# Attention of the first layer by pairs of heads, K stored once, forget gates in the first V product

## The chip, the cores and the metric

One Trainium2 chip runs the same program on 8 cores. Each core has five engines with a queue of their own: TensorE (PE in the profile; its weight loads are PEld), VectorE (DVE), ScalarE (ACT), GpSimd (POOL) and SyncE (SP), which here only starts DMAs. The metric is the device time of the slowest core in microseconds (us), the median of several runs.

## What is computed

A trunk of two layers over 512 tokens of width 1024, in float32. Only the first layer's mixer is touched. Cut to that part:

```python
proj = rmsnorm(h) @ ev_w_in            # q, k, v of 8 forget heads, q, k, v of 8 stick heads, 8 gates
log_f = log_sigmoid(proj[..., c[6]:] + ev_b_f)
# forget heads (8): causal softmax
s = q @ k.T * 64 ** -0.5 + cum[t] - cum[s]          # cum = cumsum(log_f)
o_fox = softmax(where(s_index <= t_index, s)) @ v
# stick-breaking heads (8): strict causal, no softmax
z = q @ k.T * 64 ** -0.5
log_1mb = log_sigmoid(-z)
suffix = reverse_cumsum(log_1mb) - log_1mb
o_sb = exp(log_sigmoid(z) + suffix) @ v
h = h + concat(o_fox, o_sb) @ ev_w_out
# then: SwiGLU feed-forward, a gated per-layer embedding, a sliding-window layer of the same frame, a final norm
```

Heads are 64 wide. The output must be within tolerance of the float32 reference.

## The kernel before

Each core owns 64 tokens and computes layer 0 for 192 queries (its own and the 128 before, KEPT) against a window of 512 keys, so that no core talks to another. Weights stream in as chunks of 1 MB (1024 rows by 256 columns, `in_w`), started by SP in a fixed order into slots; a slot is filled again when its chunk has been split or used. Most chunks are split into a high part (`split_hi`, ACT, L664) and a low part (`split_lo`, DVE, L979), two halves each, for products of three passes: hi*hi, lo*hi, hi*lo. The split parts have buffers of their own (`split_slot`): three in turn by chunk number up to the output projection, then four. `split_hi` waits until TensorE has used the chunk that had the buffer (`used(split_before(n))`).

A float32 matmul that isn't split is two matmul instructions on the chip, and the trace counts them so.

The attention phase runs over 16 heads s, 8 stick-breaking ones first, in groups g of four. Per head:
- `scores0` (L1511, L1515 stick; L1518, L1519 forget): the mask is written into the head's two PSUM banks by a bf16 matmul, then q by k is added. Queries of two heads lie in `q_pair`, 64 partitions each. Keys lie in `k_pad`, once for each head of the pair, with the other head's 64 partitions zero, so that every matmul spans 128 rows.
- stick: ACT takes abs, exp, ln (L715, L717, L719), DVE forms the softplus (`soft`, L1105), ACT and DVE split it (L728, L1108), TensorE adds the suffix sums (`sums0`, L1532), ACT takes the exponential into `weight_t` (L738).
- forget: DVE subtracts the keys' sums and takes row maxima (L1114), ACT takes exp with the row sum (L723), DVE normalises (L1119, L1122), TensorE transposes (`turn0`, L1540), ACT copies to `weight_t` (L738).
- `output0` (L1551): weights by `v_nat`, 128 columns wide, of which the head's own 64 are kept (`o_two`, ACT L743, DVE L1128, which forms the low part).

Between them TensorE does the projections of the next group, as listed in `FILL`: per group four V pieces (L1428 to L1430), two Q pieces (L1473, L1474), two K pieces (L1417 to L1419), and once the gates. The 8 gate columns have a chunk of their own, padded to 256 columns; TensorE makes a piece of it that costs what a K piece does. The very first V is made of unsplit weights (L1490). In the last heads the output projection (`project_out`, L1563, L1564) fills: 18 of its 64 steps (a step is one kt, two matmuls) run before the last head's output. Then follow the other steps, the embedding product and the feed-forward. During the output projection ACT and DVE walk through its 8 tiles m: each takes tile m out, makes a part of the next input, and splits half a chunk of later weights (`OUT_SPLITS`: in the order of the loop half-chunks of the output projection's fourth chunk, the embedding, the first and the second feed-forward chunk).

## Time and profile before

| | |
|---|---|
| median of 3 runs | 546.62 us (546.04 to 547.59) |
| profiled execution | 547.82 us, span of its slowest core 546.1 us |
| spans of the 8 cores | 543.2 to 546.1 us, mean granted clock 0.984 to 0.987 |
| busy: PE, PEld, DVE, ACT, POOL | 513.4, 451.1, 295.7, 263.8, 105.2 us |
| DMA | 114.48 MB, mean 210 GB/s |
| first scores to the first output projection after the last head's output | 39.18 to 218.74 us |

The profiled execution is 1.7 us longer than its own span and 1.2 us longer than the median. The page's rows in 40 slices give the busy share of an engine in tenths; one slice is 13.65 us. Matmuls overlap in the pipeline, so the difference of two starts, not the duration, is what a matmul costs in a stream.

### The profile page before, as it was taken

How to read it: one execution, taken by the hardware profiler on the slowest of the kernel's cores; microseconds unless marked ns; L12 is line 12 of the kernel's file. 1: busy time of each engine (PE TensorE's matmuls, PEld its weight loads, DVE VectorE, ACT ScalarE, POOL GpSimd, SP SyncE). 2: the span in 40 equal slices, each digit the busy share in tenths (PEclk: the TensorE clock that was granted, in tenths of full speed). 3: DMA queues.
4: the chain of work that ended last, by engine and by line, in shares of the span. 5: the costliest groups of instructions: out<-in, count | busy, mean ns of one | idle time of the engine just before them, and what ended most of it. 6: DMA issues, size and time to landing. Idle time of an engine off the chain costs nothing.

```text
span 546.1 us, 9068 instructions; the slowest of 8 cores (543.2 to 546.1 us)
## 1 busy us (share of the span) xinstructions
PE 513.4 (94%) x3678; PEld 451.1 (83%) x3678; DVE 295.7 (54%) x480; ACT 263.8 (48%) x467; POOL 105.2 (19%) x122
## 2 busy tenths in 40 slices
PE   1989989999999998999999999999999989999995
PEld 1878889998969877979999999999888667877354
DVE  1952762546564374788887878755864251111013
ACT  2846734562542354788666666444564243222021
POOL 4030000000000001652445454200556000101000
PEclk9999989999999999999999999999989989999998
DMA  8972443240060021899967576778809999999980
GB/s 204 344 244 83 155 129 105 74 157 1 1 214 19 1 78 77 259 332 338 350 215 268 193 263 200 254 258 258 283 13 325 326 344 340 345 342 344 309 320 19
DMA packets 18376, 114.48 MB, mean 210 GB/s; under 512 B 2448, under 2 KB 3216, under 8 KB 5280
## 3 DMA queue, kind: packets, MB, share of 16 engines
q1 hardware_dynamic: 18336, 113.91, 62.1%
...
## 4 chain that ended last, share of the span: by engine, by line
PE 86%; DVE 6%; issue 3%; DMA 2%; ACT 2%; SPq 0%; POOLq 0%; POOL 0%; DVEq 0%; ACTq 0%
PE ps L1563 23%; PE ps L1574 14%; PE ps L1564 10%; PE ps L1551 4%; PE ps L1490 3%; PE ps L1417 3%; PE ps L1419 3%; PE ps L1418 3%; PE ps L1519 3%; PE ps L1532 2%; PE ps L1473 2%; PE ps L1428 2%; PE ps L1430 2%; PE ps L1429 2%; DMA x_win<-in_x 2%
## 5 line engine op out<-in xcount | busy, mean ns | idle before, releaser
L979 DVE TENSOR_TENSOR w_lo<-w_raw,w_hi 128x1024 fp32r<-128x1024 f32 x108 | 146.4, 1391 | 36.0 <-ACT w_hi L664 35.9
L664 ACT ACTIVATE w_hi<-w_raw 128x1024 fp32r<-128x1024 f32 x108 | 108.4, 1050 | 25.0 <-PE ps L1564 22.2
L1563 PE MATMUL ps<-x_two,w_hi 128*128 128x384 f32 x352 | 100.7, 360 | 1.3 <-issue 1.3
L1564 PE MATMUL ps<-x_two,w_lo 128*128 128x192 f32 x352 | 88.1, 250 | 0.0
L1563 PEld LDWEIGHTS ps<-x_two,w_hi 128*128 128x128 f32 x352 | 66.1, 188 | 2.3 <-issue 2.3
L1564 PEld LDWEIGHTS ps<-x_two,w_lo 128*128 128x128 f32 x352 | 67.2, 191 | 0.0
L1574 PE MATMUL ps<-w_raw,x 128*64 128x256 f32 x416 | 50.0, 381 | 0.2 <-DVE x L1342 0.2
L1563 PE MATMUL ps<-hid_two,w_hi 128*128 128x384 f32 x176 | 50.1, 359 | 0.0
L1564 PE MATMUL ps<-hid_two,w_lo 128*128 128x192 f32 x176 | 44.1, 250 | 0.0
L604 POOL TENSOR_TENSOR g_buf<-g_buf,r_tok 128x384 f32<-128x384 f32 (+1 forms) x22 | 25.6, 1163 | 75.4 <-ACT g_buf L839 38.3
L1574 PEld LDWEIGHTS ps<-w_raw,x 128*64 128x64 f32 x416 | 28.6, 137 | 11.5 <-DVE x L1342 0.6
L897 ACT ACTIVATE y_nat<-ps 128x256 f32<-128x256 f32 x34 | 13.0, 384 | 48.1 <-PE ps L1574 48.1
L594 POOL CAST p_two<-ple_in 128x384 fp32r<-128x384 f32 x1 | 0.5, 511 | 172.9 <-PE ps L1519 172.9
L1564 PEld LDWEIGHTS ps<-hid_two,w_lo 128*128 128x128 f32 x176 | 33.6, 191 | 0.0
L738 ACT ACTIVATE weight_t<-ps 128x768 f32<-128x768 f32 x16 | 12.9, 807 | 42.1 <-PE ps L1532 26.5
L1563 PEld LDWEIGHTS ps<-hid_two,w_hi 128*128 128x128 f32 x176 | 33.0, 188 | 0.0
L1417 PE MATMUL ps<-xw,w_hi 128*128 128x512 f32 x72 | 29.4, 408 | 0.0
L1428 PE MATMUL ps<-w_hi,xw 128*128 128x256 f32 x96 | 28.8, 300 | 0.0
L1419 PE MATMUL ps<-xw,w_hi 128*128 128x512 f32 x72 | 28.3, 394 | 0.0
L1418 PE MATMUL ps<-xw,w_lo 128*128 128x512 f32 x72 | 28.3, 393 | 0.0
L1490 PE MATMUL ps<-w_raw,x_win 128*128 128x256 f32 x64 | 16.8, 428 | 11.5 <-DMA x_win<-in_x 11.5
L1430 PE MATMUL ps<-w_hi,xw 128*128 128x256 f32 x96 | 27.2, 283 | 0.0
...
## 6 DMA issues: line engine op xcount, KB each, us to landing
...
```

Source lines behind the costliest of these rows:

```text
L604: pool.tensor_tensor(g[:, c % 2, :, :], g[:, c % 2, :, :], r_two, ALU.mult).then_inc(gr_done[i], 1)
L664: act.activation(w_hi[split_slot(n)][:, HALF_CHUNK[e]], w_raw[raw_slot(n)][:, HALF_CHUNK[e]], ACT.Copy).then_inc(w_hi_done, 1)
L979: ins = dve.tensor_tensor(w_lo[split_slot(n)][:, cs], w_raw[raw_slot(n)][:, cs], w_hi[split_slot(n)][:, cs].bitcast(F32), ALU.subtract)
L1417: pe.matmul(outp, wh, hi(kt), start=first and a == 0, stop=False, skip_group_check=True)
L1418: pe.matmul(outp, wl, hi(kt), start=False, stop=False, skip_group_check=True)
L1419: ins = pe.matmul(outp, wh, lo(kt), start=False, stop=last and a == len(kts) - 1, skip_group_check=True)
L1428: pe.matmul(outp, hi[:, kt, t0:t0 + width], wh, start=kt == 0, stop=False)
L1430: ins = pe.matmul(outp, lo[:, kt, t0:t0 + width], wh, start=False, stop=kt == KT - 1)
L1490: ins = pe.matmul(ps[:, piece_bank("v", 0, b), 0:CW], x_win[:, kt, b * P:(b + 1) * P], w_raw[0][:, kt * CW:(kt + 1) * CW], start=kt == 0, ...
L1563: pe.matmul(outp, w_hi[split_slot(n)][:, c0:c0 + P], both.rearrange("q e n -> q (e n)"), start=first and a == 0, stop=False, skip_group_ch ...
L1564: ins = pe.matmul(outp[:, 0:KEPT], w_lo[split_slot(n)][:, c0:c0 + P], both[:, 0, :], start=False, stop=last and a == len(kts) - 1, skip_gr ...
L1574: ins = pe.matmul(ps[OWN * side:OWN * (side + 1), bank, 0:width], x(kt), w_raw[raw_slot(n)][:, c0:c0 + width], start=first and a < 2, stop ...
```

## The change

Heads are handled in pairs p (0 to 3 stick, 4 to 7 forget).

- Scores (`scores_of_pair`): both heads' masks first, then for each key block head 0 and head 1 in turn, each as a matmul of 64 rows (its own 64 partitions of `q_pair` and of the new `k_pair`), each into its own two banks. K is kept once, by one DVE instruction of 128 partitions where there were two of 64, and nothing is zeroed.
- Outputs (`output_of_pair`): per key block head 0 and head 1 in turn, each as a matmul of 64 columns, into partitions 0 to 63 and 64 to 127 of one bank. ACT and DVE keep both heads at once: 8 copies of 128 partitions for 16 of 64.
- Gates: their 8 columns are appended to the first V chunk (264 columns, `w_first`, scaled by the same gains); ACT keeps them with V, four transposes turn them. Their padded chunk is gone, with its DMA, its split and its product. All chunk numbers behind it fall by one.
- The first K is projected ahead of the first Q. The order of pieces (`FILL`) is rewritten by pairs: pieces between outputs and the first middle, between the two middles, and behind the second. `soft_hi` and `soft_lo` have two buffers.
- 21 steps of the output projection instead of 18 run ahead of the last output.

```diff
-GROUP_CHUNK = [0, 4, 7, 10]
-GATE_CHUNK = 3
-N_OUT = [13, 62]
-N_EMB = [17, 18]
-N_FFN = [19, 66]
+GROUP_CHUNK = [0, 3, 6, 9]
+FCW = CW + NFOX
+N_OUT = [12, 61]
+N_EMB = [16, 17]
...
-    slots = [n % RAW_A for n in range(N_LATER)] + list(WINDOW_SLOT)
+    slots = [(n - 1) % RAW_A for n in range(N_LATER)] + list(WINDOW_SLOT)
...
+    w_first = at("w_first", [P, KT, FCW], F32, RAW_KB[3])
...
-    k_pad = at("k_pad", [P, 4, 2, SEQ], F32, 160)
+    k_pair = at("k_pair", [P, 4, SEQ], F32, 160)
...
+    soft_hi = [at(f"soft_hi_{i}", [P, 2, 2 * KEPT], F32R, kb) for i, kb in enumerate((S + 11, 168))]
+    soft_lo = [at(f"soft_lo_{i}", [P, 2, 2 * KEPT], F32R, kb) for i, kb in enumerate((S + 14, 171))]
...
+        FILL = [([("qk", 0, 3), ("gate", 0, 0)], [("qk", 0, 2)], [("v", 1, 0)])]
         for g in range(1, 4):
-            FILL[4 * g - 2:4 * g + 2] = [[("v", g, 0), ("qk", g, 0)], [("qk", g, 1), ("v", g, 1)], [("v", g, 2), ("v", g, 3)],
-                                         [("qk", g, 2), ("qk", g, 3)]]
-        PIECES = FIRST + [piece for fill in FILL for piece in fill]
+            FILL.append(([("v", g, 1), ("qk", g, 1)], [("qk", g, 0)], [("v", g, 2)]))
+            FILL.append(([("v", g, 3), ("qk", g, 3)], [("qk", g, 2)], [("v", g + 1, 0)] if g < 3 else []))
+        FILL.append(([], [], []))
...
+            def exponents(s):
+                act.wait_ge(fx_neg, s - 7)
+                for a in range(2):
+                    c = 2 * (s % 2) + a
+                    act.activation(score[s % 2][0:TILE, a, :], score[s % 2][0:TILE, a, :], ACT.Exp, bias=neg_max[0:TILE, c:c + 1],
+                                   accum_out=row_sum[0:TILE, c:c + 1]).then_inc(fx_exp, 1)
...
+            def keep_output(p):
+                act.wait_ge(pv_ready, p + 1)
+                act.activation(o_two[:, (4 + p) % 8, 0, :], ps[:, 1, 0:KEPT], ACT.Copy).then_inc(o_hi_done, 1)
...
+                else:
+                    exponents(s)
+                    keep_output(p - 1)
+                    exponents(s + 1)
+                    keep_values(FILL[p][0])
+                if p == 0:
+                    split_hi(4)
+                elif p % 2 == 0:
+                    split_hi(3 + HL_A * g)
+                    split_hi(4 + HL_A * g)
+                back(s)
...
-                    for half in range(2):
-                        rs = slice(64 * half, 64 * half + 64)
-                        ins = dve.tensor_tensor(k_pad[rs, slot, half, :], ps[rs, bank, :], r_win[rs, :], ALU.mult)
-                    ins.then_inc(qk_done, 1)
+                    dve.tensor_tensor(k_pair[:, slot, :], ps[:, bank, :], r_win[:, :], ALU.mult).then_inc(qk_done, 1)
...
+            def row_maxima(s):
+                f, t = s - 8, 2 * (s % 2)
+                dve.wait_ge(z_ready, s + 1)
+                dve.wait_ge(f_in, 16 * NFOX)
+                for a in range(2):
+                    dve.tensor_tensor_reduce(score[s % 2][0:TILE, a, :], ps[0:TILE, z_bank[s % 2] + a, :], f_keys[0:TILE, f, :],
+                                             1.0, LOWEST, ALU.subtract, ALU.max, row_max[0:TILE, t + a:t + a + 1]).then_inc(fx_max, 1)
+                dve.wait_ge(fx_max, 2 * f + 2)
+                dve.tensor_scalar(neg_max[0:TILE, t:t + 2], row_max[0:TILE, t:t + 2], -1.0, None, ALU.mult).then_inc(fx_neg, 1)
+            def normalize(s):
+                f, t = s - 8, 2 * (s % 2)
+                dve.wait_ge(fx_exp, 2 * f + 2)
+                dve.reciprocal(row_inv[0:TILE, t:t + 2], row_sum[0:TILE, t:t + 2]).then_inc(fx_inv, 1)
+                dve.wait_ge(fx_inv, f + 1)
+                for a in range(2):
+                    ins = dve.tensor_scalar(score[s % 2][0:TILE, a, :], score[s % 2][0:TILE, a, :], row_inv[0:TILE, t + a:t + a + 1], None, ALU.mult)
+                ins.then_inc(fx_norm, 1)
...
+                    row_maxima(s)
+                    row_maxima(s + 1)
+                    normalize(s)
+                    keep_output_lo(p - 1)
+                    normalize(s + 1)
...
             def project_gates(*piece):
-                weights(GATE_CHUNK)
                 emptied(("gate", 0, 0))
-                product(ps[:, piece_bank("gate", 0, 0), :], GATE_CHUNK, lambda kt: kt * CW, lambda kt: xw_hi[:, kt, :],
-                        lambda kt: xw_lo[:, kt, :], range(KT)).then_inc(gate_ready, 1)
-
-            def scores0(s):
-                g, i = divmod(s, 4)
-                slot, half = (2 * g + i // 2) % 4, i % 2
-                pe.wait_ge(qk_done, 4 * g + 2 + 2 * (i // 2))
-                if s >= 2:
-
-                    pe.wait_ge(wt_done, s - 1)
-                bank = z_bank[s % 2]
-                for a in range(2):
-                    if g < 2:
-                        pe.matmul(ps[:, bank + a, 0:2 * KEPT], ident_b[:, :], sb_mask[:, 2 * a:2 * a + 2, :].rearrange("q b n -> q (b n)"),
-                                  start=True, stop=False, skip_group_check=True)
-                        for b in (2 * a, 2 * a + 1):
+                for b in range(KB_):
+                    ins = pe.transpose(ps[0:NFOX, piece_bank("gate", 0, 0), b * P:(b + 1) * P], gate_nat[:, b, :], ident[:, :])
+                ins.then_inc(gate_ready, 1)
+            def scores_of_pair(p):
+                pe.wait_ge(qk_done, 2 * p + 2)
+                if p:
+                    pe.wait_ge(wt_done, 2 * p)
+                for t in range(2):
+                    for a in range(2):
+                        if p < 4:
+                            pe.matmul(ps[:, z_bank[t] + a, 0:2 * KEPT], ident_b[:, :], sb_mask[:, 2 * a:2 * a + 2, :].rearrange("q b n -> q (b n)"),
+                                      start=True, stop=False, skip_group_check=True)
+                        else:
+                            pe.matmul(ps[0:TILE, z_bank[t] + a, :], ident_b[:, 0:TILE], fox_mask[:, a, :], start=True, stop=False, skip_group_check=True)
+                for b in range(KB_ if p < 4 else 2):
+                    for t in range(2):
+                        rows = slice(64 * t, 64 * t + 64)
+                        if p < 4:
                             c0 = first_query(b)
-                            ins = pe.matmul(z_block(s, b, c0), k_pad[:, slot, half, b * P:(b + 1) * P], q_pair[:, slot, c0:KEPT],
+                            ins = pe.matmul(z_block(t, b, c0), k_pair[rows, p % 4, b * P:(b + 1) * P], q_pair[rows, p % 4, c0:KEPT],
                                             start=False, stop=False, skip_group_check=True)
-                    else:
-                        pe.matmul(ps[0:TILE, bank + a, :], ident_b[:, 0:TILE], fox_mask[:, a, :], start=True, stop=False, skip_group_check=True)
-                        ins = pe.matmul(ps[0:TILE, bank + a, :], q_pair[:, slot, a * TILE:(a + 1) * TILE], k_pad[:, slot, half, :],
-                                        start=False, stop=True, skip_group_check=True)
-                ins.then_inc(z_ready, 1)
+                        else:
+                            ins = pe.matmul(ps[0:TILE, z_bank[t] + b, :], q_pair[rows, p % 4, b * TILE:(b + 1) * TILE], k_pair[rows, p % 4, :],
+                                            start=False, stop=True, skip_group_check=True)
+                        if b == (KB_ if p < 4 else 2) - 1:
+                            ins.then_inc(z_ready, 1)
...
-            def output0(s):
-                g, i = divmod(s, 4)
-                pe.wait_ge(wt_done, s + 1)
+            def output_of_pair(p):
+                g = p // 2
+                pe.wait_ge(wt_done, 2 * p + 2)
                 pe.wait_ge(v_done, 4 * g + 4)
-                if s:
-                    pe.wait_ge(o_lo_done, s)
+                if p:
+                    pe.wait_ge(o_lo_done, p)
                 for b in range(KB_):
                     c0 = first_query(b)
-                    ins = pe.matmul(ps[:, 1, c0:KEPT], v_nat[:, g % 2, b, (i // 2) * P:(i // 2 + 1) * P],
-                                    weight_t[s % 2][:, b // 2, (b % 2) * KEPT + c0:(b % 2) * KEPT + KEPT],
-                                    start=b == 0, stop=b == KB_ - 1, skip_group_check=True)
+                    for t in range(2):
+                        v0 = (2 * (p % 2) + t) * HD
+                        ins = pe.matmul(ps[64 * t:64 * t + 64, 1, c0:KEPT], v_nat[:, g % 2, b, v0:v0 + HD],
+                                        weight_t[t][:, b // 2, (b % 2) * KEPT + c0:(b % 2) * KEPT + KEPT],
+                                        start=b == 0, stop=b == KB_ - 1, skip_group_check=True)
                 ins.then_inc(pv_ready, 1)
...
+            for p in range(PAIRS):
+                middle = sums0 if p < 4 else turn0
+                scores_of_pair(p)
+                if p:
+                    output_of_pair(p - 1)
+                for piece in FILL[p][0]:
+                    project[piece[0]](*piece[1:])
+                if p == PAIRS - 1:
+                    project_out(1, EARLY)
+                    project_out(2, EARLY)
+                middle(2 * p)
+                for piece in FILL[p][1]:
+                    project[piece[0]](*piece[1:])
+                if p == PAIRS - 1:
+                    for m in range(3):
+                        project_out(m, LATE[6:7])
+                middle(2 * p + 1)
+                for piece in FILL[p][2]:
+                    project[piece[0]](*piece[1:])
+                if p == PAIRS - 2:
                     project_out(0, EARLY)
-                    project_out(1, EARLY)
-                if s == NHEADS - 1:
-                    project_out(2, EARLY)
-                middle(s)
-                for piece in FILL[s]:
-                    if s % 2 and piece[0] == "v":
-                        project_v(*piece[1:])
-                if s % 2 and s + 1 < NHEADS:
-                    scores0(s + 1)
-                if s:
-                    output0(s - 1)
-            output0(NHEADS - 1)
+            output_of_pair(PAIRS - 1)
```

TensorE, second pair of stick heads. Before: the scores of its first head, the output of the head before, the scores of its second (in the first row of each head's scores stand the waits):

```order
L1511 MATMUL ps<-sb_mask,ident_b 128x384 [waits wt_done,qk_done]
L1515 MATMUL ps<-q_pair,k_pad 128x192 x2
L1511 MATMUL ps<-sb_mask,ident_b 128x384
L1515 MATMUL ps<-q_pair,k_pad 128x192
L1515 MATMUL ps<-q_pair,k_pad 128x128
L1551 MATMUL ps<-weight_t_117,v_nat 128x192 [waits v_done,wt_done]
L1551 MATMUL ps<-weight_t_117,v_nat 128x192 x2
L1551 MATMUL ps<-weight_t_117,v_nat 128x128
L1511 MATMUL ps<-sb_mask,ident_b 128x384 [waits wt_done,qk_done]
L1515 MATMUL ps<-q_pair,k_pad 128x192 x2
```

After, the same place:

```order
L1537 MATMUL ps<-sb_mask,ident_b 128x384 [waits wt_done,qk_done]
L1537 MATMUL ps<-sb_mask,ident_b 128x384 x3
L1546 MATMUL ps<-q_pair,k_pair 128x192 x6
L1546 MATMUL ps<-q_pair,k_pair 128x128 x2
L1585 MATMUL ps<-weight_t_121,v_nat 64x192 [waits v_done,wt_done]
L1585 MATMUL ps<-weight_t_122,v_nat 64x192
L1585 MATMUL ps<-weight_t_121,v_nat 64x192
L1585 MATMUL ps<-weight_t_122,v_nat 64x192
```

Four masks stand together, then eight score matmuls, then the outputs of both heads of the pair before in turn; scores and outputs now wait for both heads' weights of that pair.

ACT, while TensorE makes the tiles m = 1, 2 and then m = 5 of the output projection; `w_hi_N` are the buffers of the high part. Before, the split of the projection's last chunk and, further on, that of the first feed-forward chunk:

```order
L664 ACTIVATE w_hi_72<-w_raw_49 128x1024 [waits delta_ready,slot_in_0]
L792 ACTIVATE low<-ps 128x192 [waits delta_ready]
...
L792 ACTIVATE low<-ps 128x192 [waits h_done,delta_ready]
L669 ACTIVATE x_two<-h,gains 128x192 [waits h_done]
L675 ACTIVATE sq<-h 128x192 [waits sq_step]
L664 ACTIVATE w_hi_71<-w_raw_59 128x1024 [waits delta_ready,slot_in_10]
L792 ACTIVATE low<-ps 128x192 [waits h_done,delta_ready]
```

After:

```order
L669 ACTIVATE w_hi_72<-w_raw_51 128x1024 [waits delta_ready,slot_in_2]
L807 ACTIVATE low<-ps 128x192 [waits delta_ready]
...
L807 ACTIVATE low<-ps 128x192 [waits h_done,delta_ready]
L674 ACTIVATE x_two<-h,gains 128x192 [waits h_done]
L680 ACTIVATE sq<-h 128x192 [waits sq_step]
L669 ACTIVATE w_hi_72<-w_raw_59 128x1024 [waits delta_ready,slot_in_10]
L807 ACTIVATE low<-ps 128x192 [waits h_done,delta_ready]
```

The sequence is the same; what moved is who had the buffer. (`w_first` shifts the names by one: `w_hi_71` before is `w_hi_72` after.) Before, the projection's last chunk and the first feed-forward chunk are split into two different buffers; after, into one and the same. So `delta_ready`, for which the feed-forward split waits, must have reached 8 tiles, where it was 6.

## Rows read from the trace of the kernel before

**Rows 1.** Stages: us; busy PE, PEld, DVE, ACT, POOL; granted clock; DMA share, GB/s.
```profile
39.20:74.10 34.90, 32.57 (x212) 30.07 (x212) 21.06 (x26) 22.68 (x29) 0.00 (x0) 1.00 0.32 114
74.10:78.00 3.90, 3.86 (x13) 3.52 (x14) 2.89 (x6) 1.17 (x2) 0.00 (x0) 0.56 0.79 227
...
134.70:218.70 84.00, 80.61 (x492) 67.48 (x490) 44.59 (x101) 35.58 (x69) 1.52 (x2) 1.00 0.18 63
218.70:237.80 19.10, 17.85 (x124) 17.65 (x124) 16.17 (x25) 15.26 (x36) 14.50 (x14) 1.00 0.89 281
237.80:394.00 156.20, 155.96 (x1094) 154.36 (x1094) 120.68 (x127) 92.90 (x134) 53.54 (x45) 1.00 0.79 268
```

**Rows 2.** Timeline of PE: start, us, line, matmul, in brackets idle before and releaser.
```profile
61.01 0.34 PE L1511 MATMUL ps<-sb_mask,ident_b 128*128 128x384 bf16 x1 [0.99 <-DVE k_pad L1023]
...
62.54 0.65 PE L1551 MATMUL ps<-weight_t,v_nat 128*128 128x192 f32 x3
```

**Rows 3.** The same view: outputs and K pieces, one at the lower clock.
```profile
74.14 2.33 PE L1551 MATMUL ps<-weight_t,v_nat 128*128 128x192 f32 x8 [1.38 <-DVE o_two L1128]
76.11 0.77 PE L1417 MATMUL ps<-xw,w_hi 128*128 128x512 f32 x1
...
82.50 0.25 PE L1532 MATMUL ps<-soft_hi,neg_tri 128*128 128x192 f32 x1
...
99.80 1.41 PE L1551 MATMUL ps<-weight_t,v_nat 128*128 128x192 f32 x8
100.97 0.42 PE L1473 MATMUL ps<-xw,w_hi 128*128 128x384 f32 x1
...
103.31 0.41 PE L1417 MATMUL ps<-xw,w_hi 128*128 128x512 f32 x1
...
108.78 0.25 PE L1532 MATMUL ps<-soft_hi,neg_tri 128*128 128x192 f32 x1
```

**Rows 4.** The same view: a forget head's scores.
```profile
160.25 0.38 PE L1518 MATMUL ps<-fox_mask,ident_b 128*96 128x512 bf16 x1
160.46 1.02 PE L1519 MATMUL ps<-k_pad,q_pair 128*96 128x512 f32 x2
161.32 0.38 PE L1518 MATMUL ps<-fox_mask,ident_b 128*96 128x512 bf16 x1
```

**Rows 5.** The same view: the end of the attention phase and the next idle time.
```profile
216.41 1.43 PE L1551 MATMUL ps<-weight_t,v_nat 128*128 128x192 f32 x8 [0.89 <-DVE o_two L1128]
218.74 0.41 PE L1563 MATMUL ps<-o_two,w_hi 128*128 128x384 f32 x1 [0.90 <-DVE o_two L1128]
...
237.85 0.41 PE L1563 MATMUL ps<-x_two,w_hi 128*128 128x384 f32 x1 [1.26 <-issue]
```

**Rows 6.** The same view, layer 1: matmuls of 64 columns, then of 32 rows.
```profile
429.72 1.90 PE L1574 MATMUL ps<-w_raw,x 128*64 128x256 f32 x16
...
439.32 0.81 PE L1785 MATMUL ps<-swa_mask,ident_b 128*128 128x384 bf16 x4
440.06 3.84 PE L1791 MATMUL ps<-k,q 32*128 32x192 f32 x32
```

**Rows 7.** Groups by line and shape, 0 to 230 us: busy, mean ns of one.
```profile
L738 ACT ACTIVATE weight_t<-ps 128x768 f32<-128x768 f32 x16 | 12.9, 807 | 42.1 <-PE ps L1532 26.5 <-PE ps L1540 15.6
...
L723 ACT ACTIVATE score<-score,small 96x512 f32<-96x512 f32 x16 | 11.4, 714 | 23.3 <-DVE small L1117 23.3
...
L1114 DVE CUSTOM_DVE_ANT_0 score<-ps,f_keys 96x512 f32<-96x512 f32 x16 | 10.3, 679 | 8.0 <-PE ps L1519 7.9
...
L1122 DVE TENSOR_SCALAR score<-score,small 96x512 f32<-96x512 f32 x16 | 7.4, 505 | 0.3
...
L719 ACT ACTIVATE score<-score 128x768 f32<-128x768 f32 x8 | 6.8, 846 | 0.3
```

**Rows 8.** Timelines of ACT and DVE during the output projection.
```profile
230.13 1.05 ACT L664 ACTIVATE w_hi<-w_raw 128x1024 fp32r<-128x1024 f32 x1
...
231.21 1.57 DVE L979 TENSOR_TENSOR w_lo<-w_raw,w_hi 128x1024 fp32r<-128x1024 f32 x1
```

312 lines of the change are left out of this document (140 added, 172 removed).

## The prediction

> **What bounds the kernel now.** I read the table of stages first [rows 1]. From 78 us on TensorE is busy all the time but for gaps that can be counted, its clock is at its upper level nearly everywhere, and but for a short stretch DMA is busy a third of the attention phase or less. ACT is busy 35.6 of 84 us in the forget half, DVE 44.6. So TensorE's own work sets the time of this phase. The timeline of PE, read next, gives its gaps between 39.18 and 218.74 us: 0.99, 1.38, then 3.4 in the forget half (84.0 less 80.6 busy), of which 0.89 and 0.90 stand at its end, 5.8 us in all [rows 1, 2, 3, 5]. Behind the phase comes one gap of 1.26 us at 237.85 and then none up to 394 us [rows 1, 5]. The loads of layer 1's weights are started by layer 0's progress, so what the attention phase gains should reach the end of the kernel whole, unless the seam at 237 us takes some back.
>
> **The change part by part.** T0 is the first output projection behind the last head's output, 218.74 us now.
>
> Do tiles run side by side in float32? Two stretches of layer 1 show it [rows 6]. In the row of 64 columns (two halves of the array in turn) 16 matmul instructions of 256 columns take 1.90 us, the last one's pipeline included. Its last instruction stays 0.38 us in the pipe, so 1.52 us lie between the first start and the last: 8 pairs at 0.216 us, and 0.216 is what one instruction alone costs (two passes of 256 columns at 2.4 GHz are 0.213). That is full overlap. In the row of 32 rows by 128 columns, four groups of eight stand behind one another; 32 instructions of 192 columns would take 31 times 0.160 and 0.32, or 5.3 us, one by one, and took 3.84, though only neighbouring groups could overlap. Both clocks were at the upper level.
>
> Stick scores. A head costs 1.53 us now [rows 2], its neighbour by its parts 1.49 (two masks, six matmuls of 192 columns, two of 128, priced in a moment), a pair 3.0. Then: four masks at 0.161 (0.81 us for four, of which 0.33 is the last one's pipeline, [rows 6]) are 0.64. A head's q by k is six instructions of 192 columns at 0.160 and two of 128 at 0.107, 1.17 us, for both heads at once. Changing to tiles costs about 0.10: the masks of layer 1 start at 439.32, four of them end their columns at 439.96, the tiles start at 440.06 [rows 6]. With the change out of it, 2.01 us. Saved 3.9 us in 4 pairs.
>
> Forget scores. A head costs twice the 1.07 us between its masks [rows 4], a pair 4.28. Then 4 masks at 0.21 (160.25 to 160.46), four instructions of 512 columns at 0.427 for both heads, 0.10 and 0.10: 2.77. Saved 6.1 us in 4 pairs.
>
> Outputs. One costs 1.17 us [rows 3], two 2.34; a pair side by side 1.17 and 0.10, 1.27. Saved 8.6 us in 8 pairs.
>
> Gates. Their product costs what a K piece does, 5.47 us (103.31 to 108.78, [rows 3]); four transposes of 128 columns are estimated at 0.5 from the masks' rate, twice over for float32. Saved 5.0. The first V grows by 8 of 256 columns: 0.4 to 0.5 us lost. Q's last step is shorter than K's two copies, and at the first scores I take 0.2 us lost in sum. The chunk's DMA, its split (2 us of ACT, 2.4 of DVE) and the halved keeping of outputs lie beside TensorE's work and count nothing.
>
> The clock. After the gap of 1.38 us the clock was at 0.56 between 74.1 and 78 us, in part at the level of 1.2 GHz [rows 1]: the output there took 1.97 us for 1.17, the K piece 6.39 for 5.47 [rows 3]. Those 1.7 us go if the gap goes.
>
> Gaps. In pairs, the work between scores and the first middle is an output, a V and a K piece, 9.6 us; the chain through ACT and DVE to it is at most seven ACT steps of 0.85 [rows 7] and one of DVE, about 6.5 us. For a forget head it is row maxima (twice 0.68 and their reads, 1.75), exp (1.8) and normalising (1.2), [rows 7]: with the second head's maxima and exp between, 5 us for the first head and 7 for the second. So no gap is left in pairs 0 to 6 but 0.1. In pair 7 there are no pieces. Counted from its scores: TensorE stands at 7.5 us behind two projections of six steps, the first head is normalised at 7.65; the second transposes are reached at 9.3, the second head is normalised at 9.8; the copy to `weight_t` (0.81, [rows 7]) is now waited for before the one output, 1.05; and the output is kept as now, 0.90. Together 2.8 us with latencies for 5.8: saved 3.0. The three steps that moved ahead of T0 cost 0.85 there.
>
> Up to T0: 3.9 + 6.1 + 8.6 + 5.0 + 1.7 + 3.0 - 0.2 - 0.85 = 27.3 us saved.
>
> Behind T0 the change has a cost that its words don't name. ACT splits the first feed-forward chunk at T0 + 11.39 us now (230.13), DVE follows at once [rows 8], and DVE's row of work has no holes there. Then that split waits for tile 8 of the output projection. TensorE has 43 steps left at T0, 12.26 us at 0.285 (17.85 us busy for 62 steps here, less 0.2 for the last one's pipeline, [rows 1]), and 0.25 to the end of the pipeline, 12.5; ACT would be there at 11.1, since the first tiles come 0.3 earlier. So ACT and DVE slip by 1.4 us, and the feed-forward, which now starts at T0 + 19.11 [rows 5] behind DVE's second `emb` sum, by the wait in the code, starts at T0 + 20.2: 1.1 lost. TensorE, which arrives 0.9 earlier, stands there in two gaps, about 1.4 us before the last embedding product and 1.9 behind it. Gaps of 0.99 and 1.38, 13 us apart, went before the slow clock above, and a single 1.26 did not [rows 1, 5]; with 3.3 us in 4 I expect a slow stretch, at the 1.7 us that the one in rows 3 cost. Sum: 27.3 - 1.1 - 1.7 = 24.5 us. The profiled execution, 547.8, becomes 523.3; the median, 546.6, becomes **522.1 us**.
>
> **Bounds.** Overlap of 64-row tiles is not in the trace, only that of 32 rows: none at all gives back 10.0 and makes 532. A tile change costs 0 to 0.26 (the whole distance from the last mask's start to the first tile): 24 changes, 2.4 less to 3.8 more. The slow stretch costs 0 to 2.5.
>
> **Rivals.** (a) Tiles are strictly served in order. Head 0's two passes then stand ahead of head 1's, and one pass of each group runs alone: 0.16 by 12 and 0.43 by 4, 3.6 us more, 525.7. The row of sixteen speaks against it: it would need nine steps and read 2.12 us, not 1.90. The Trainium skill ("TensorE: Matmul & The Clock Gate", Part 3, what overlaps and what doesn't) states such an order, matmuls start and end as they stand in the program; on this row I don't follow it for tiles.
>
> (b) A new wait in each pair: both heads' weights must be ready before the next pair's scores, where one head's was enough. ACT's copy (0.81) must fit under the V piece behind the second middle (2.9 us), but a split that itself waits for the K piece stands ahead of ACT's first copy in pairs 2, 4 and 6. If it slips by 1 to 1.5 us in 6 pairs, 6 to 9 come back: 528 to 531. For it: DVE's K and Q keeping stands behind `split_lo` in these pairs. Against: both engines are under 60% busy.
>
> (c) The seam costs nothing, because ACT isn't late or the clock holds: 519.3 to 521.
>
> (d) Slower than before. Small tiles count as little work and TensorE stays at 1.2 GHz. The phase then has about 149 us of matmul work at 2.4 GHz (179.6 less 27.3 less the 2.8 of gaps), and each microsecond of it at half speed adds one: from 24.5 us of work on, a sixth of the phase, the kernel is slower; all of it makes 671. Against it: both tile stretches of layer 1 ran at the upper level, which their rates above show.
>
> (e) The tiles don't overlap at all, rows nor columns: 522.1 + 3.9 + 6.1 + 8.6, 541.
>
> **How the numbers follow.** Forecast (520 to 524.5) 0.52, (a) 0.06, (b) 0.17, (c) 0.15, (d) 0.02, (e) with its half (rows alone, 532) 0.05, something else faster 0.03. The range 517 to 531 takes in (a), (b), (c) and the bounds of the tile changes, and leaves out 0.1. A measurement of this kernel can tell 0.3% (1.6 us) from no change; faster by more than that 0.97, within 0.01, slower 0.02.
>
> **What would show it.** In the profile after: stick scores of a pair about 2.0 us apart from mask to first output, an output pair 1.27, forget scores 2.8; tile pairs that start together, also at the head of a group; no gap over 0.3 us between 40 and 175 us and no slow stretch there; T0 near 191.4 us; two gaps before the feed-forward, at T0 + 17 and T0 + 20.2, ended by DVE, and PEclk under 1 behind them; from there on the same distances as now. Wrong would be: gaps with ACT's `weight_t` or DVE's q as releaser in front of each pair's scores (b), or tile starts one pass apart (a, e).

## The result and the profile after

| | before | after |
|---|---|---|
| median of the runs | 546.9 us (546.04 to 547.59) | 524.3 us (523.98 to 526.61) |
| ratio, 95% interval | | 0.9595 (0.9574 to 0.9616) |
| span of the slowest core, profiled | 546.1 us | 522.6 us |
| first scores to T0 | 179.6 us, 178.1 in one core | 152.4 us, on each of 8 cores within 0.1 |
| T0 to the feed-forward | 19.1 us | 19.8 us (5 cores), 20.1 us (3 cores) |
| feed-forward to the down product | 104.6 to 104.7 us | 104.6 to 107.4 us |
| gate product to layer 1's keys | 24.9 us | 24.9 to 26.7 us |
| down product to gate product | 50.1 us | 50.1 us |
| layer 1's masks to the end | 106.7 to 107.0 us | 106.9 to 107.1 us, 108.7 in one core |

In some executions of any kernel the cores of one or more dies run at a lower granted clock all over; they are left out, and where an experiment had few others, I use the distances on the undisturbed cores, those whose mean granted clock was 0.975 or more, and the median of these cores' spans (before: 542.8 to 543.3 us on each of three chips).

The stages of the slowest core after, in the columns of [rows 1]:
```profile
37.06:78.00 40.94, 40.94 (x302) 36.71 (x304) 21.05 (x27) 22.96 (x31) 0.00 (x0) 1.00 0.40 138
78.00:118.00 40.00, 40.00 (x307) 36.78 (x304) 20.41 (x31) 23.42 (x31) 0.00 (x0) 1.00 0.23 80
118.00:157.00 39.00, 39.00 (x272) 32.63 (x272) 23.39 (x54) 16.91 (x33) 0.00 (x0) 1.00 0.22 82
157.00:189.50 32.50, 30.63 (x223) 24.74 (x221) 19.73 (x45) 16.40 (x31) 1.50 (x2) 1.00 0.18 66
...
202.00:209.57 7.57, 5.05 (x34) 4.62 (x33) 6.20 (x10) 6.54 (x17) 5.20 (x7) 0.94 0.98 320
209.57:217.00 7.43, 7.43 (x34) 7.43 (x35) 5.31 (x10) 4.84 (x8) 0.69 (x1) 0.61 0.99 333
```
PE is busy without a hole for 120 us, where [rows 1] had gaps and a stretch at a clock of 0.56. What is idle before T0 is the last 1.87 us. Two things are new behind it: 2.5 us idle before 209.57, and then a clock of 0.61.

The timeline of PE on the same core: a stick pair, a forget pair, the end of the phase, and the seam to the feed-forward. They answer to [rows 2 to 5].
```profile
55.06 0.82 PE L1537 MATMUL ps<-sb_mask,ident_b 128*128 128x384 bf16 x4
55.81 1.47 PE L1546 MATMUL ps<-q_pair,k_pair 64*128 64x192 f32 x16
57.21 1.41 PE L1585 MATMUL ps<-weight_t,v_nat 128*64 128x192 f32 x16
58.56 0.39 PE L1454 MATMUL ps<-w_hi,xw 128*128 128x256 f32 x1
...
119.86 1.02 PE L1540 MATMUL ps<-fox_mask,ident_b 128*96 128x512 bf16 x4
120.81 1.96 PE L1549 MATMUL ps<-k_pair,q_pair 64*96 64x512 f32 x8
122.70 1.41 PE L1585 MATMUL ps<-weight_t,v_nat 128*64 128x192 f32 x16
...
183.85 0.83 PE L1571 MATMUL ps<-ident,score 96*128 96x96 f32 x8
...
185.38 0.83 PE L1571 MATMUL ps<-ident,score 96*128 96x96 f32 x8
187.17 1.42 PE L1585 MATMUL ps<-weight_t,v_nat 128*64 128x192 f32 x16 [0.96 <-ACT weight_t L747]
189.50 0.41 PE L1597 MATMUL ps<-o_two,w_hi 128*128 128x384 f32 x1 [0.91 <-DVE o_two L1143]
...
207.06 0.44 PE L1597 MATMUL ps<-p_two,w_hi 128*128 128x384 f32 x1 [0.82 <-DVE low L1206]
...
209.57 0.66 PE L1597 MATMUL ps<-x_two,w_hi 128*128 128x384 f32 x1 [1.71 <-issue]
```
Read the starts: the stick scores of a pair take 57.21 less 55.06, 2.15 us, the forget scores 2.84, a pair of outputs 58.56 less 57.21, 1.34. Both transposes of the last pair (L1571) come without a wait. At the seam the feed-forward starts 20.07 us after T0, behind two gaps. ACT's timeline shows what it stood for:
```profile
200.34 0.35 ACT L680 ACTIVATE sq<-h 128x192 f32<-128x192 f32 x1
202.28 1.06 ACT L669 ACTIVATE w_hi<-w_raw 128x1024 fp32r<-128x1024 f32 x1 [1.59 <-PE ps L1598]
```
It waits 1.59 us for the output projection's last tile before it splits the first feed-forward chunk.

The slowest cores of both traces, step by step: the first scores 2.1 us earlier (2.0 of it the arrival of x, which moves from run to run), 27.1 less to T0, then 1.0 more to the feed-forward, 2.7 more to the down product, 1.8 more from the gate product to layer 1's keys, and 0.2 in the rest: 23.5 less.

Where single starts matter, these are those of the 16 score instructions of the pair at 55.81, in us from the trace, head by head:
```
head 0: 55.815 56.082 56.244 56.407 56.569 56.732 56.894 57.003
head 1: 55.822 56.088 56.251 56.413 56.576 56.738 56.901 57.010
```
From the first one on, the two tiles start 6 to 7 ns apart.

### The profile page after: what moved, and what is told of

The parts are those of the page before. It is cut to its first block, busy times and chain, and to the rows that moved or that the text cites. A ratio compares the mean times of both kernels' runs of the same rounds, so it can differ in the third digit from the quotient of the medians.

```text
span 522.6 us, 8978 instructions; the slowest of 8 cores (518.1 to 522.6 us)
## 1 busy us (share of the span) xinstructions
PE 495.4 (95%) x3658; PEld 431.7 (83%) x3658; DVE 284.2 (54%) x461; ACT 259.3 (50%) x461; POOL 100.0 (19%) x120
## 4 chain that ended last, share of the span: by engine, by line
PE 90%; DVE 5%; issue 2%; DMA 1%; ACT 1%; SPq 0%; POOLq 0%; POOL 0%; DVEq 0%; ACTq 0%
PE ps L1597 24%; PE ps L1608 15%; PE ps L1598 11%; PE ps L1563 3%; PE ps L1516 3%; PE ps L1443 3%; PE ps L1444 3%; PE ps L1445 3%; PE ps L1454 2%; PE ps L1499 2%; PE ps L1455 2%; PE ps L1456 2%; PE ps L1585 2%; DMA x_win<-in_x 1%; PE ps L1549 1%
## 5 line engine op out<-in xcount | busy, mean ns | idle before, releaser
L994 DVE TENSOR_TENSOR w_lo<-w_raw,w_hi 128x1024 fp32r<-128x1024 f32 x106 | 143.4, 1390 | 35.2 <-ACT w_hi L669 35.2
L669 ACT ACTIVATE w_hi<-w_raw 128x1024 fp32r<-128x1024 f32 x106 | 106.5, 1050 | 29.9 <-PE ps L1598 23.7
L1597 PE MATMUL ps<-x_two,w_hi 128*128 128x384 f32 x352 | 103.5, 367 | 1.7 <-issue 1.7
L1598 PE MATMUL ps<-x_two,w_lo 128*128 128x192 f32 x352 | 89.3, 254 | 0.0
L1597 PEld LDWEIGHTS ps<-x_two,w_hi 128*128 128x128 f32 x352 | 67.7, 192 | 2.7 <-issue 2.7
L1598 PEld LDWEIGHTS ps<-x_two,w_lo 128*128 128x128 f32 x352 | 68.8, 195 | 0.0
L1597 PE MATMUL ps<-hid_two,w_hi 128*128 128x384 f32 x176 | 50.1, 359 | 0.0
L1608 PEld LDWEIGHTS ps<-w_raw,x 128*64 128x64 f32 x416 | 28.6, 137 | 11.5 <-DVE x L1368 0.6
L838 ACT ACTIVATE low<-ps 128x384 f32<-128x384 f32 x22 | 10.8, 491 | 36.2 <-PE ps L1598 36.0
L1455 PE MATMUL ps<-w_lo,xw 128*128 128x256 f32 x96 | 27.1, 283 | 0.0
L1456 PE MATMUL ps<-w_hi,xw 128*128 128x256 f32 x96 | 27.1, 283 | 0.0
L1516 PE MATMUL ps<-w_first,x_win 128*128 128x264 f32 x64 | 17.0, 430 | 9.5 <-DMA x_win<-in_x 9.5
L1443 PE MATMUL ps<-xw,w_hi 128*128 128x512 f32 x64 | 25.7, 402 | 0.0
```

What stands on the lines that cost most here:

```text
L669: act.activation(w_hi[split_slot(n)][:, HALF_CHUNK[e]], w_raw[raw_slot(n)][:, HALF_CHUNK[e]], ACT.Copy).then_inc(w_hi_done, 1)
L994: ins = dve.tensor_tensor(w_lo[split_slot(n)][:, cs], w_raw[raw_slot(n)][:, cs], w_hi[split_slot(n)][:, cs].bitcast(F32), ALU.subtract)
L1443: pe.matmul(outp, wh, hi(kt), start=first and a == 0, stop=False, skip_group_check=True)
L1455: pe.matmul(outp, hi[:, kt, t0:t0 + width], wl, start=False, stop=False)
L1456: ins = pe.matmul(outp, lo[:, kt, t0:t0 + width], wh, start=False, stop=kt == KT - 1)
L1516: ins = pe.matmul(ps[:, piece_bank("v", 0, b), 0:FCW], x_win[:, kt, b * P:(b + 1) * P], w_first[:, kt, :], start=kt == 0, stop=kt == KT - 1)
```

## The experiments

**1. The changed kernel again, twice.**

> The changed kernel once more, as the neighbour of the three runs beside it. The ratio to before stays at 0.9595 within 0.002. Every core again has 152.4 us from the first scores to T0 and 19.8 to 20.1 from T0 to the feed-forward. Two accounts of the clock differ here. If the slow stretches behind the seam and in the gate phase follow from gaps in TensorE's work, they return in about the same places, with lengths that scatter from core to core: 104.6 to 107.4 us from the feed-forward to the down product, 24.9 to 26.7 from the gate product to layer 1's keys. If they belonged to that one execution, the distances go back to 104.6 and 24.9 in all cores.

> The changed kernel once more, on the chip of the two runs beside it: ratio to before 0.9595 within 0.003, 152.4 us from the first scores to T0 in all cores, T0 + 19.8 or 20.1 for the feed-forward, 106.1 or more from there to the down product in most cores and 25.8 or more from the gate product to layer 1's keys. If the slow stretches belonged to single executions, 104.6 and 24.9 in most.

152.4 us from the first scores to T0 in every undisturbed core, both times. T0 to the feed-forward was 19.8 (20.1 in one), from there 106.0 or 106.1 in the first run and 104.6 or 106.2 in the second, from the gate product to the keys 25.8 to 26.0. The median span of undisturbed cores is 521.4 and 520.0 us against 543.0 and 543.3 for before. So both the gain and the two longer distances belong to the kernel; the length of the first varies between a few values, 104.6, 106.2 and 107.4.

**2. The row tiles priced alone.**
```diff
-                        rows = slice(64 * t, 64 * t + 64)
+                        rows = slice(0, P)
```
(in `scores_of_pair`)

> The changed kernel with the scores' products over all 128 rows again; each then sums both heads, so the scores' values are not the reference's, and everything behind them runs on those. It prices the row tiles alone. By the sum: the second head's products no longer overlap, 1.17 us in 4 stick pairs and 1.71 in 4 forget pairs, less one change of tile (0.09) in each of 8: 10.8 more, 163.2 us from the first scores to T0. If row tiles had brought less than they cover (the rates of the array shared by two tiles), 5 to 8 more.

535.6 us (535.35 and 535.76), ratio to before 0.979 (0.976 to 0.982), and 162.4 us from the first scores to T0. A stick pair and a forget pair on its timeline of PE:
```profile
53.64 0.82 PE L1537 MATMUL ps<-sb_mask,ident_b 128*128 128x384 bf16 x4
54.30 2.56 PE L1546 MATMUL ps<-q_pair,k_pair 128*128 128x192 f32 x16
56.79 1.41 PE L1585 MATMUL ps<-weight_t,v_nat 128*64 128x192 f32 x16
...
121.46 1.02 PE L1540 MATMUL ps<-fox_mask,ident_b 128*96 128x512 bf16 x4
122.32 3.60 PE L1549 MATMUL ps<-k_pair,q_pair 128*96 128x512 f32 x8
125.85 1.41 PE L1585 MATMUL ps<-weight_t,v_nat 128*64 128x192 f32 x16
```
3.15 and 4.39 us for 2.15 and 2.84: the tiles are worth 1.00 and 1.55. The second head's matmuls are 1.17 and 1.71, so the change of tile that comes with them costs 0.17 and 0.16, not my 0.09. Over 8 pairs that is 0.6 of the 0.8 us by which the total missed, 10.0 for 10.8.

**3. The column tiles priced alone.**
```diff
-                        v0 = (2 * (p % 2) + t) * HD
-                        ins = pe.matmul(ps[64 * t:64 * t + 64, 1, c0:KEPT], v_nat[:, g % 2, b, v0:v0 + HD],
+                        v0 = (p % 2) * P
+                        ins = pe.matmul(ps[:, 1, c0:KEPT], v_nat[:, g % 2, b, v0:v0 + P],
...
-                                        start=b == 0, stop=b == KB_ - 1, skip_group_check=True)
+                                        start=b == t == 0, stop=t == 1 and b == KB_ - 1, skip_group_check=True)
```


> The changed kernel with the outputs' products 128 columns wide again, each head's over the whole pair's values and both summed in the same bank, so that the outputs' values are not the reference's. It prices the column tiles alone. By the sum: 1.17 us more in each of 8 pairs, less one change of tile (0.09): 8.6 more, 161.0 us from the first scores to T0. If ACT and DVE set the pace of a pair by now, less of it shows, down to 4.

161.0 us from the first scores to T0, as the sum had it, and 532.8 us for the kernel. ACT and DVE don't set the pace of a pair: all of the 8.6 us show.

**4. The order of the tiles.**
```diff
-                for b in range(KB_ if p < 4 else 2):
-                    for t in range(2):
+                for t in range(2):
+                    for b in range(KB_ if p < 4 else 2):
```
(and the same in `output_of_pair`)

> The changed kernel with all of head 0's tile matmuls of a pair ahead of head 1's, in scores and outputs, for the order by blocks that alternates the heads; the same work in the same tiles. Account A (tiles overlap only with the neighbour in the program): a pair costs 1.1 more in stick scores, 1.6 in forget scores and 1.0 in the outputs, 4 and 4 and 8 times, less what overlaps where the two heads meet, 0.1 to 0.4 each time: from the first scores to T0 165 to 171 us for 152.4. Account B (TensorE looks further ahead and starts whatever tile is free): 152.4 to 154. The alternation in the order would then be worth nothing.

160.8 us from the first scores to T0, 532.3 us for the kernel: between the two accounts. The starts of the 16 score instructions of the second pair, from the trace:
```
head 0: 55.494 55.761 55.923 56.086 56.248 56.411 56.573 56.682
head 1: 56.254 56.521 56.683 56.846 57.008 57.171 57.333 57.442
```
Head 1's first instruction is the ninth in the program and starts with the fifth, 6 ns behind it; then both heads go on side by side until head 0 has no more. So the ninth instruction passes the sixth to the eighth, but not the fifth: TensorE starts a matmul of a free tile beside the one four instructions ahead of it in the program, no earlier. Each of these matmuls has a weight load of its own in front of it, and no run here tells whether the reach counts matmuls alone or the loads too. A forget pair has four instructions a head, all within that reach, and so it costs the same in this order as in the other:
```profile
123.88 1.02 PE L1540 MATMUL ps<-fox_mask,ident_b 128*96 128x512 bf16 x4
124.83 1.97 PE L1549 MATMUL ps<-k_pair,q_pair 64*96 64x512 f32 x8
126.73 2.12 PE L1585 MATMUL ps<-weight_t,v_nat 128*64 128x192 f32 x16
```
1.90 us for the scores (1.89 after), and 2.04 for 1.34 in the outputs, whose heads have eight each. There, too, head 1's first instruction starts with head 0's fifth, at 127.435 behind 127.429, so the reach is the same for tiles of columns. The Trainium skill ("TensorE: Matmul & The Clock Gate", Part 3, what overlaps and what doesn't) lets matmuls start strictly as they stand in the program; by that the forget pair would need, by estimate, seven steps of 0.43, 3.0 us. It took 1.90, and for tiles of different rows or columns the measurement decides against that order.

**5. The price of a change of tile.**
```diff
                 for b in range(KB_):
                     c0 = first_query(b)
+                    if b == 2:
+                        pe.matmul(ps[:, 1, 384:512], ident[:, :], ident[:, :], start=True, stop=True, skip_group_check=True)
                     for t in range(2):
```


> The changed kernel with one transpose of a 128x128 identity (whole array, two passes, 0.22 us as in the run with filled gaps) into unused columns between the second and the third block of every output of a pair. That adds two changes of tile to each of 8 outputs. If a change costs what the trace of the changed kernel suggests (0.25 us from the last mask to the first row tile where 0.16 are its own, 0.20 from the last row tile to the first column tile and from the last column tile on where 0.11 are its own: 0.09 each), an output pair grows from 1.34 to 1.74, and the way from the first scores to T0 from 152.4 to 155.6. If a change is free and the 0.09 are something else (the first weights of a tile that can't be loaded ahead, once in a pair), 1.56 and 154.2. If it costs 0.26, the upper bound of my prediction, 2.08 and 158.3.

156.9 us to T0, between the account by 0.09 and the upper bound. Its timeline of PE:
```profile
55.18 0.87 PE L1587 MATMUL ps<-weight_t,v_nat 128*64 128x192 f32 x8
55.98 0.49 PE L1584 MATMUL ps<-ident 128*128 128x128 f32 x2
56.40 0.77 PE L1587 MATMUL ps<-weight_t,v_nat 128*64 128x192 f32 x8
57.09 0.38 PE L1454 MATMUL ps<-w_hi,xw 128*128 128x256 f32 x1
```
An output pair takes 57.09 less 55.18, 1.91 us, 0.57 more than 1.34. With 0.22 for the transpose, 0.17 or 0.18 remain for each of two changes, as in experiment 2. The starts tell why I had seen only part: a change delays the first instruction behind it by 0.09 to 0.10 and the second by another 0.05 to 0.10 (55.815 to 56.082 above is 0.267 where the later ones are 0.162; with 128 rows, experiment 2, the first score matmul follows the masks without such a delay). That TensorE has to drain when the tiling mode changes stands in the Trainium skill ("TensorEngine Tiling (Array Packing)", Key Properties). The trace agrees, and 0.17 us is the price here.

**6. The wait at the seam, put into the kernel before.**
```diff
-    if n == N_FFN[0] + 1:
+    if n in (N_FFN[0], N_FFN[0] + 1):
```
(in `split_before`, so that the first feed-forward chunk's split waits for tile 8; nothing else differs)

> The kernel before, with the one wait alone that the change adds behind T0: the split of the first feed-forward chunk waits for tile 8 of the output projection, not tile 6. My theory: ACT slips by 1.0 to 1.4 us there, the feed-forward starts at T0 + 19.8 to 20.3 for 19.1 and behind a gap above 2 us, and a slow stretch of 0 to 2.8 us follows in part of the cores: 0.7 to 3.5 us slower than before (ratio 1.001 to 1.006). Rival (the seam's 0.8 us come from the earlier arrival of TensorE or from the changed order of the last three steps, not from this wait): ratio 1.000 within 0.001 and T0 + 19.1.

> The kernel before with the late split of the first feed-forward chunk once more, for its time. By my theory T0 + 20.7 for the feed-forward in undisturbed cores (19.1 before), 106.2 to 107.5 from there to the down product (104.6 before), and 2.5 to 4.5 us slower than before on the same chip, ratio 1.005 to 1.008. By the rival, for which the seam's cost in the changed kernel comes from TensorE's earlier arrival: ratio below 1.002.

The feed-forward starts 20.7 us after T0 in three of the four undisturbed cores (22.3 in the fourth, which had taken 1.6 less up to T0: there the slow stretch lies behind T0, not ahead), and the median span of undisturbed cores goes from 543.0 to 547.2 and from 543.3 to 547.5: 4.2 us both times for one wait, more than the 0.7 to 3.5 that I had expected the first time. PE's timeline and stages on core 1 of the first run:
```profile
235.26 0.44 PE L1563 MATMUL ps<-p_two,w_hi 128*128 128x384 f32 x1 [0.89 <-DVE low L1180]
...
237.77 0.66 PE L1563 MATMUL ps<-x_two,w_hi 128*128 128x384 f32 x1 [1.70 <-issue]
```
```profile
237.70:246.00 8.30, 8.23 (x38) 7.98 (x40) 5.41 (x11) 5.40 (x9) 0.72 (x1) 0.64 1.00 337
```
The same two gaps as after the change, and the same fall of the clock behind them, in a kernel whose attention phase is untouched. That shows the cause of the later start: 1.6 us are the wait. The rest is the clock: here, where one of the four cores still takes 104.6 us to the down product and the others 106.1 to 107.4, and at the gate product, where three of the four now take 25.8 to 26.5 us to the keys for 24.9. The core with 22.3 shows one thing more. Its two gaps ahead of T0 are those of [rows 5], and there the clock fell right behind them:
```profile
214.95 0.65 PE L1563 MATMUL ps<-o_two,w_hi 128*128 128x384 f32 x1 [0.90 <-DVE o_two L1128]
```
```profile
214.90:218.90 4.00, 3.95 (x17) 3.98 (x18) 1.31 (x3) 1.74 (x5) 1.19 (x2) 0.57 0.90 336
```
In [rows 5] the same matmul took 0.41. The same gaps can thus be followed by a slow stretch or by none.

**7. The wait taken out of the changed kernel.**
```diff
-    return n % HL_A if n < N_FFN[0] else (0, 3, 1, 2)[(n - N_FFN[0]) % HL]
+    return n % HL_A if n < N_FFN[0] else (2, 3, 1, 0)[(n - N_FFN[0]) % HL]
...
-HOME_SLOT = {14: 203, 15: 211, 16: 48, 17: 32, 18: 56}
-HOME_CHUNK = {14: 51, 15: 51, 16: 53, 17: 54, 18: 54}
+HOME_SLOT = {14: 203, 15: 211, 16: 32, 17: 56, 18: 48}
+HOME_CHUNK = {14: 51, 15: 51, 16: 53, 17: 53, 18: 54}
```
The buffers of the other feed-forward chunks are dealt out anew with it.

> The changed kernel, with the buffers of the feed-forward's chunks dealt out so that the first of them takes the buffer of the third output chunk, which tile 6 of the output projection frees, not tile 8. My theory (the wait for tile 8 is what the seam costs): ACT's idle time of 1.6 us before that split goes to 0.3 or less, the feed-forward starts at T0 + 18.7 to 19.1 for 19.8 to 20.1, the gap of 1.7 us before it shrinks to 0.7 to 1.0, and with a shorter gap the slow stretch is rarer: 1 to 3 us faster than the changed kernel. Rival (the seam's length is set by the number of ACT and DVE steps behind tile 1, and the wait only takes the place of time that would pass anyway): the feed-forward stays at T0 + 19.8 or later and the kernel's time is the same within 0.3 us.

> The kernel with the early split of the first feed-forward chunk once more, for its time. It stays at T0 + 18.8 for the feed-forward in all cores, one gap of 1.7 us ahead of it, and 104.6 or 106.2 from there to the down product from core to core. 1.0 us faster than the changed kernel on the same chip by the split alone; up to 2.6 if the slow stretch stays away in all cores, which one gap instead of two makes likelier. A rival says that the slow stretch is as frequent as before, since one gap of 1.7 is enough for it: then 1.0.

T0 to the feed-forward is 18.8 us in every core of both runs, 1.0 less, and ACT isn't idle in front of that split any more. One gap is left, which ends at core 2's feed-forward:
```profile
207.53 0.41 PE L1597 MATMUL ps<-x_two,w_hi 128*128 128x384 f32 x1 [1.72 <-issue]
```
The median span of undisturbed cores is 519.1 and 519.3 us, 2.3 and 0.7 under the changed kernel's (521.4 and 520.0 on the same chips). The slow stretch didn't go: five of the eight undisturbed cores still had 106.2 us to the down product, three 104.6. One gap of 1.7 us is enough for it, in part of the cases. Nor did the gate product recover: 26.1 to 26.8 us to the keys, the three gaps of 0.5, 0.8 and 0.8 us unchanged, where most cores of the changed kernel had 25.8 to 26.0. So the wait explains the seam, and not the longer way at the gate product.

**8. TensorE kept at work in its gaps.**
```diff
+            def fill(bank, count):
+                for i in range(count):
+                    pe.matmul(ps[:, bank, 384:512], ident[:, :], ident[:, :], start=True, stop=True, skip_group_check=True)
...
+                    if n == N_GATE[0] and ready is not None and kt in (4, 5, 6):
+                        fill(GATE_BANKS[0], 3 if kt == 4 else 6)
...
+                if m >= KT - 2:
+                    fill(EMB_BANKS[m], 14 if m == KT - 1 else 6)
```


> The changed kernel, with TensorE kept at work in its waits: 6 and 14 transposes of a 128x128 identity (0.11 us each) into unused columns ahead of the last two embedding products, and 3, 6 and 6 ahead of the three late steps of the first gate product. They lie in gaps of 0.8, 1.7, 0.5, 0.8 and 0.8 us and should cost 0.2 us at most. Theory (the clock falls because TensorE stands still): the slow stretches go, in all cores 104.6 to 104.9 us from the feed-forward to the down product and 24.0 to 24.6 from the gate product to layer 1's keys, 1.5 to 4 us faster than the changed kernel. Rival (the clock falls for another reason: the two seams' place in time, or power drawn by the other cores): 104.6 to 107.4 and 24.9 to 26.7 as now, and the same time within 0.4 us.

The fillers at the gate product carry the start flag, which begins the sums of their bank anew, so the first gate tile lacks its first steps here. What the start flag of one matmul marks as unwritten is, by the Trainium skill ("PSUM — Partial Sum Buffer", the zero region), the whole bank in the quadrants of partitions that it writes, not the columns written. With the flag off, in experiment 9, nothing of the sums is lost.

I had taken half the length of a filler: each is two instructions of 0.11 us. 14 of them overfill the gap of 1.7, and the feed-forward starts at T0 + 21.3. The clock is what the run was for. In both undisturbed cores it is 104.5 us from the feed-forward to the down product, and in all eight 23.5 or 23.6 from the gate product to the keys, where the changed kernel had 24.9 to 26.7. The median span of undisturbed cores is 519.0 us for 521.4, although the fillers cost 1.5 at the seam. Core 0 behind the start of its feed-forward, then 1.0 to 13.0 us behind the start of its gate product:
```profile
209.50:217.00 7.50, 7.50 (x51) 6.10 (x50) 4.92 (x10) 4.62 (x6) 0.71 (x1) 1.00 0.99 326
...
365.11:369.11 4.00, 4.00 (x35) 4.00 (x35) 3.87 (x9) 1.58 (x4) 3.76 (x7) 1.00 0.03 6
369.11:373.11 4.00, 4.00 (x32) 4.00 (x31) 1.27 (x5) 3.09 (x5) 1.09 (x2) 1.00 0.00 0
373.11:377.11 4.00, 4.00 (x30) 4.00 (x29) 2.89 (x5) 2.78 (x8) 1.96 (x3) 1.00 0.00 0
```
The same three stretches of the changed kernel on core 4, whose gaps of 0.49, 0.79 and 0.80 us stand between 368 and 371.4:
```profile
368.00:372.00 4.00, 1.87 (x9) 0.94 (x8) 3.87 (x9) 1.58 (x4) 3.77 (x7) 1.00 0.32 135
372.00:376.00 4.00, 3.98 (x17) 3.78 (x18) 1.66 (x5) 2.67 (x3) 1.10 (x2) 0.55 0.00 0
376.00:380.00 4.00, 4.00 (x18) 4.00 (x18) 1.51 (x4) 1.44 (x4) 0.33 (x1) 0.59 0.02 4
```
and of the kernel before, with gaps of 0.49, 0.79 and 0.79:
```profile
393.54:397.54 4.00, 1.89 (x9) 0.95 (x8) 3.86 (x9) 1.58 (x4) 3.76 (x7) 1.00 0.15 61
397.54:401.54 4.00, 3.99 (x19) 3.78 (x20) 1.58 (x5) 2.67 (x3) 1.09 (x2) 0.66 0.00 0
401.54:405.54 4.00, 4.00 (x28) 4.00 (x27) 2.04 (x5) 2.38 (x6) 1.20 (x2) 0.92 0.02 4
```
In the first of the three stretches all engines but TensorE do the same work. With the gaps the granted clock falls behind them, to 0.55 and 0.59 after the change and to 0.66 and 0.92 before, where it comes back earlier; without them it stays at 1.00. The same gaps, with the same work beside them, therefore cost 1.6 us before and mostly 2.5 or more after the change.

The fillers don't lift the clock everywhere. From layer 1's masks to the end both undisturbed cores take 108.3 us, for 106.9 to 107.1 in most cores of the changed kernel.

**9. Both repairs together.** Experiment 7's edit, and fillers of the right length, without the start flag at the gate product:
```diff
+            def fill(bank, count, start=True):
+                for i in range(count):
+                    pe.matmul(ps[:, bank, 384:512], ident[:, :], ident[:, :], start=start, stop=start, skip_group_check=True)
...
+                if m == KT - 1:
+                    fill(EMB_BANKS[m], 7)
...
+                    if n == N_GATE[0] and ready is not None and kt in (4, 5, 6):
+                        fill(GATE_BANKS[0], 2 if kt == 4 else 3, False)
```


> The changed kernel with the earlier split of the first feed-forward chunk (as in the run with the early split) and with shorter fillers than in the run with filled gaps: each of those transposes takes two passes, 0.22 us, so 7 now stand ahead of the last embedding product (1.56 us in a gap of 1.72) and 2, 3 and 3 ahead of the three late steps of the first gate product (0.44, 0.66, 0.66 in gaps of 0.5, 0.8, 0.8). They write unused columns, and nothing of the result is touched. My theory (both costs add, and the clock holds where TensorE doesn't stand still): T0 + 18.8 for the feed-forward, 104.5 from there to the down product, 22.8 to 23.3 from the gate product to layer 1's keys, in every undisturbed core: 4.5 to 6.5 us faster than the changed kernel, which had 19.8, 106.1 and 25.8 in most. Rival (the fillers were long enough only because they filled beyond the gaps; the rest of 0.15 us in each lets the clock fall all the same): 106.1 and 25.8 stay, and only the 1.0 us of the split is gained.

520.3 us (519.06 to 521.12), ratio to before 0.951 (0.948 to 0.954), outside the changed kernel's interval. All eight cores have 18.8, 104.6 and 23.3 us for the three distances: from T0 to the feed-forward, from there to the down product, and from the gate product to layer 1's keys. Its seam on core 0, timeline of PE and the stage behind it:
```profile
205.78 1.83 PE L1592 MATMUL ps<-ident 128*128 128x128 f32 x14
207.36 0.42 PE L1603 MATMUL ps<-p_two,w_hi 128*128 128x384 f32 x1
...
208.30 0.41 PE L1603 MATMUL ps<-x_two,w_hi 128*128 128x384 f32 x1
```
```profile
208.30:216.00 7.70, 7.70 (x50) 6.30 (x51) 6.37 (x14) 6.09 (x10) 1.39 (x2) 1.00 1.00 334
```
This is the version to keep: the median span of undisturbed cores is 516.1 us, 4 to 5 under the changed kernel and 3 under experiment 7's, on another chip. Against that stand 0.3 to 1.1 us that five of the eight cores lose behind layer 1's masks (107.4 to 108.2 us to the end, 107.1 in the others). Part of that was there to be had before the change, too: the kernel before loses 1.6 us at the gate product (24.9 for 23.3).

## The prediction, step by step

**What bounds the kernel**: held. TensorE's own work set the phase and sets it still; nothing of the 27 us was given back at the end, except what the seams took.

**Up to T0**, 27.5 us forecast from the first scores on (the sum of 27.3 with the 0.2 lost ahead of them put back), 27.2 measured. Term by term:

| | forecast | measured |
|---|---|---|
| stick scores, 4 pairs | 3.9 | 3.4 (3.0 to 2.15) |
| forget scores, 4 pairs | 6.1 | 5.8 (4.28 to 2.84) |
| outputs, 8 pairs | 8.6 | 8.0 (2.34 to 1.34) |
| gates | 5.0 | 4.9 (5.47 to 0.53) |
| slow clock in the phase | 1.7 | 1.7, none left |
| gaps | 3.0 | 3.9 (5.8 to 1.87) |
| three steps moved | -0.85 | -0.85 |

The tiles overlap wholly, as the row of sixteen in layer 1 had said. The 1.7 us of the clock were no certain gain: one of the eight cores before kept a clock of 1.00 behind the same gap, and took 178.1 us up to T0. Two terms were mis-sized. A change of tile was taken at 0.10 us, from the distance between the end of the masks' columns and the first tile; experiments 2 and 5 give 0.17, since the second instruction is late as well. With 0.17 the sum of a stick pair is 0.64, 0.17, 1.17 and 0.17, the measured 2.15, and that of an output pair the measured 1.34. Some 24 changes make that 1.4 to 1.7 us. And the gaps of the last pair were overestimated by 0.9: I had both transposes wait, and neither does (183.85 and 185.38 above); what the three moved steps and the projections cover is enough. The measured terms add up to 26.9, so 0.3 of the 27.2 have no place of their own.

**Behind T0.** The hidden cost was there, for the reason given: ACT's split waits for tile 8, and the feed-forward comes 0.7 to 1.0 us later against T0, forecast 1.1. Experiments 6 and 7 show it from both sides, by adding the wait alone and by taking it away. The forecast put the start at T0 + 20.2, and it was 19.8 or 20.1, behind gaps of 0.8 to 0.9 and 1.7 us where 1.4 and 1.9 were forecast. The slow stretch behind the two gaps came as well, at 0 to 2.8 us from core to core, and 2.7 on the slowest, forecast 1.7.

**The step that failed** is the last one, "from there on the same distances as now". At the first gate product of layer 0 the same three gaps stand as before, but the slow stretch behind them costs 0.9 to 1.8 us more in seven of eight cores. The forecast took a stretch that it didn't look at for fixed, although [rows 1] end at 394 us, ahead of these gaps. Experiments 8 and 9 show that the fall needs the gaps; why it lasts longer in the changed kernel than before, and why lengths come in a few values, stays open. It isn't the new attention phase itself, since experiment 6 lengthens it in the kernel before; nor is it the wait at the seam alone, since experiment 7 takes that away and the gate product stays as slow.

**The sum**: 24.5 us forecast, 23.5 between the two slowest cores of the profiled executions, 22.6 between the medians. 522.1 forecast, 524.3 measured, in the range of 517 to 531. That the slowest cores come within 1.0 us of the forecast is in part luck: 2.0 of the 23.5 are the arrival of x, 11.5 us in the one trace and 9.5 in the other, which the change doesn't touch. Without them the gain there is 21.5, 3.0 short: 1.8 at the gate product, 1.0 more at the seam's slow stretch, and small terms. In the mean of the eight cores, whose slow stretches are shorter, it is 23.4, of which an earlier first score is 0.3.

**The rivals.** (a), tiles in strict order, is refuted by the starts of the pair at 55.81, where both heads go on 6 to 7 ns apart, and by experiment 4, in which a strict order would have cost more still; that its 525.7 lies near the result is chance. (b), a new wait in each pair, didn't come: no gap from the first scores to 187 us. (c), a seam without cost, is what experiment 9 makes of the kernel, not what the change did. (d), the clock low under small tiles, didn't come: 1.00 in all stages of the phase. (e), no overlap, would have been experiments 2 and 3 together.
